# A mixer and mixture-of-experts trunk: the first job's rows by one product, the third lane's first expert unbranched, norm sums over channel tiles on VectorE, the final scaling on ScalarE

## The edit

- The first job's rows come from a product with the one-hot places as the weights, 512 columns at a time, and stand untransposed in PSUM; ScalarE copies them to the tile of gathered rows, and the transposes that all later jobs use follow. The index table comes after these transposes.
- The queue no longer waits for the third lane's weights, reads its first expert and branches on it. That expert is 1, as loaded.
- The layernorm's four channel tiles are added on VectorE in two instructions for each mean, and one matmul is left for each. The norm's later parts move one step back. Two of three splits leave GpSimd for VectorE, and convolution taps move from steps 24 to 31 to steps 32 to 39.
- At the end VectorE multiplies by the gain and ScalarE by the inverse root; the first tile's two halves are loaded by a DMA each.
- TensorE does products that nothing reads ("busy") in three waits: 13 before the first projection, 18 before the rows of the second norm are transposed, 19 before the ranks.
- The first half of the first low part is made after the first scaling of h, and the two row products wait for their own half of the adaLN sums only.

New semaphores are left out of the diff.

```diff
--- before
+++ after
...
@@ -393,8 +395,9 @@
                 place(s0 + l, ("lev", qd, l))
             for n, x_ in enumerate(("x1", "x2", "x3", "x4", "x5")):
                 place(s0 + NLEV + 1 + n, (x_, qd))
-        for n in range(4):
-            place(40 + n, ("ln", n))
+        for n, s0 in enumerate((40, 42, 43, 44)):
+            place(s0, ("ln", n))
+        place(41, ("lnq",))
         O_NORM, O_SPLIT = {}, {}
         for qd in range(2):
             x4_step = at_step[("q", 4 * qd + 3)] + 1 + NLEV + 4
@@ -403,12 +406,12 @@
                 O_SPLIT.setdefault(x4_step + 3 + max(0, h - 1), []).append((qd, h))
         gn = chunks.index(("ga", 0))
 
-        POOL_SPLITS = [steps[at_step[z]][2] + 1 for z in (("q", 4), ("q", 6), ("gb", 6))]
+        POOL_SPLITS = [steps[at_step[z]][2] + 1 for z in (("gb", 6),)]
 
         tap_order = [(w, ct) for ct in range(CT) for w in range(5)]
         tap_order += [(w, ct) for w in range(5, CW) for ct in range(CT)]
         tap_at = {tap: i for i, tap in enumerate(tap_order)}
-        taps = {(4, 12): 5, (12, 16): 4, (16, 24): 3, (24, 32): 4, (32, 36): 2, (36, 40): 1}
+        taps = {(4, 12): 5, (12, 16): 4, (16, 28): 3, (28, 32): 2, (32, 40): 3}
         conv_upto, total_taps = {}, 0
         for (s0, s1), n in taps.items():
             for q in range(s0, s1):
@@ -520,16 +523,7 @@
             sp.wait_ge(s_lg, TT)
             for c in (4, 5):
                 expert_load(sp, 1, 2, c)
-            for c in range(6):
-                sp.wait_ge(s_er[2][c], 16)
             sp.wait_ge(s_jb, 1)
-            e2 = sp.value_load(jobs_i[0:1, 2 * MAXR:2 * MAXR + 1], min_val=0, max_val=NE - 1)
-            with sp.If(e2 == 1):
-                for c in range(6):
-                    expert_load(sp, e2, 2, c, 16)
-            with sp.Else():
-                for c in range(6):
-                    expert_load(sp, e2, 2, c)
             last = last_round(sp)
 
             with sp.Fori(1, last + 1) as r:
@@ -547,10 +541,12 @@
                             expert_load(sp, now[s], s, c)
 
             sp.wait_ge(s_ys, last * (16 * LANES) + (16 * LANES + 16))
-            for tt in range(TT):
+            sp.dma_start(fin[0][:, 0, :], y_dram[0:P, :]).then_inc(s_fl0, 16)
+            sp.dma_start(fin[0][:, 1, :], y_dram[T:T + P, :]).then_inc(s_fl[0], 16)
+            for tt in range(1, TT):
                 sp.dma_start(fin[tt][:, :, :], y_dram.rearrange("(c a p) d -> a p c d", c=2, p=P)[tt]).then_inc(s_fl[tt], 16)
             for tt in range(TT):
-                sp.wait_ge(s_fo, tt + 1)
+                sp.wait_ge(s_fa, 3 * tt + 3)
                 sp.dma_start(out[P * tt:P * (tt + 1), :], fin[tt][:, 0, :]).then_inc(s_out, 16)
             sp.wait_ge(s_out, 16 * TT)
 
@@ -563,6 +559,10 @@
                 pe.matmul(outap, a_hi, b_lo, start=False, stop=False)
                 return pe.matmul(outap, a_lo, b_hi, start=False, stop=last)
 
+
+            def busy(bank, count):
+                for _ in range(count):
+                    pe.matmul(bank[:, 0:P], ident, ident, start=True, stop=True)
 
             pe.wait_ge(s_par, 16 * 2)
 
@@ -602,6 +602,7 @@
             ada_columns(0)
             ada_rows(1, 1)
             ada_columns(1)
+            busy(ha[:, 3, :], 13)
             pe.wait_ge(s_lf, 1)
             for k in range(4):
                 pe.wait_ge(s_hl, k + 1)
@@ -709,19 +710,15 @@
                     mm.then_inc(s_x5, 1)
 
             def layernorm_part(n):
+                pe.wait_ge(s_l0, 2 * n + 2)
                 if n == 0:
-                    pe.wait_ge(s_cv, CW * CT)
                     pe.wait_ge(s_st, 16)
-                else:
-                    pe.wait_ge(s_la, 1)
-                for ct in range(CT):
-                    mm = pe.matmul(pp[:, 512 * n:512 * n + 512], mean_c, (usq if n else acc)[:, ct, :],
-                                   start=(ct == 0), stop=(ct == CT - 1))
+                mm = pe.matmul(pp[:, 512 * n:512 * n + 512], mean_c, usq[:, 0, :], start=True, stop=True)
                 mm.then_inc(s_l1, 1)
 
             def rows_part(n):
 
-                pe.wait_ge(s_aa, 16 * 4)
+                pe.wait_ge(s_aa, 32 + 32 * n)
                 if n:
                     pe.wait_ge(s_rw, 1)
                 else:
@@ -772,6 +769,8 @@
                             layernorm_part(what[1])
                     elif what[0] == "row":
                         rows_part(what[1])
+                    elif what[0] == "lnq":
+                        pass
                     else:
                         quad_part(*what)
 
@@ -799,6 +798,7 @@
                                        h2T[:, kb, P * tt:P * tt + P], start=(h == 0), stop=(h == 1))
                 mm.then_inc(s_lg, 1)
 
+            busy(pp[:, 512:1024], 18)
             h2_transpose(0)
             h2_transpose(1)
             logits(0)
@@ -814,6 +814,7 @@
                                start=True, stop=True)
             mm.then_inc(s_sT, 1)
 
+            busy(ha[:, 3, :], 19)
             pe.wait_ge(s_dv, 1)
             pe.matmul(pp[:, 576:640], tri, rt[:, 20, :], start=True, stop=False)
             pe.wait_ge(s_cu, 2)
@@ -821,31 +822,32 @@
             pe.matmul(pp[:, 640:656], ones, rt[:, 25, 48:64], start=True, stop=True).then_inc(s_rk, 1)
 
             pe.wait_ge(s_p1, 1)
-            for kb in range(KT):
-                q = P * (kb % (KT // GT)) + JS * (kb // (KT // GT))
-                for tt in range(TT):
-                    mm = pe.matmul(pp[:, q:q + JS], h2_t[:, tt, P * kb:P * kb + P], place0[:, tt, :],
+            for tt in range(TT):
+                for i in range(GT):
+                    mm = pe.matmul(pp[JS * i:JS * i + JS, 0:DG_], place0[:, tt, :], h2_t[:, tt, DG_ * i:DG_ * i + DG_],
                                    start=(tt == 0), stop=(tt == TT - 1))
-            mm.then_inc(s_xp, 1)
-
-            pe.wait_ge(s_oh1, 1)
-            pe.wait_ge(s_oj, 1)
-            for c in range(2 * TT):
-                for i in range(GT):
-                    mm = pe.matmul(pp[JS * i:JS * i + JS, 704:704 + NPOS], slot1[:, c, :], job1[:, c, :],
-                                   start=(c == 0), stop=(c == 2 * TT - 1))
-            mm.then_inc(s_ix, 1)
-
-
-            def tokens(j):
-                pe.wait_ge(s_g, j * 16)
-                pe.wait_ge(s_he, j)
+            mm.then_inc(s_fr1, 1)
+
+            def table():
+                pe.wait_ge(s_oj, 2)
+                for c in range(2 * TT):
+                    for i in range(GT):
+                        mm = pe.matmul(pp[JS * i:JS * i + JS, 704:704 + NPOS], slot1[:, c, :], job1[:, c, :],
+                                       start=(c == 0), stop=(c == 2 * TT - 1))
+                mm.then_inc(s_ix, 1)
+
+            def tokens(j, first=False):
+                if first:
+                    pe.wait_ge(s_xc, 1)
+                else:
+                    pe.wait_ge(s_g, j * 16)
+                    pe.wait_ge(s_he, j)
                 for c in range(KT // GT):
                     mm = pe.transpose(pp[:, P * c:P * c + P], xg[:, P * c:P * c + P], ident)
                 mm.then_inc(s_xp, 1)
 
             def ff_half(r, s, c, out_ps):
-                pe.wait_ge(s_er[s][c], r * 16 + (32 if s == 2 else 16))
+                pe.wait_ge(s_er[s][c], r * 16 + 16)
                 w = expert_view(s, c)
                 for k in range(4):
                     kb = 4 * (c % 2) + k
@@ -900,6 +902,8 @@
                 if not first:
                     down(j - 1, back, (s - 1) % LANES, second)
 
+            tokens(0, True)
+            table()
             for s in range(LANES):
                 lane(s, 0, s, 0, s == 0, s == 1)
             last = last_round(pe)
@@ -1050,6 +1054,7 @@
                     act.activation(osq[:, 0, :], ha[:, 0, :], ACT.Sqrt, scale=1024.0, bias=eps32[:, 0:1]).then_inc(s_rt, 1)
                 elif what == ("ln", 0):
                     act.wait_ge(s_ld, 1)
+                    act.wait_ge(s_l1, 1)
                     act.activation(usq[:, :, :], acc[:, :, :], ACT.Square).then_inc(s_la, 1)
                 elif what == ("ln", 1):
                     act.wait_ge(s_l1, 2)
@@ -1117,7 +1122,9 @@
                     act.wait_ge(s_up, j)
                 act.activation(heT[:, :, :].rearrange("p c n -> p (c n)"), pp[:, 0:DG_], ACT.Copy).then_inc(s_he, 1)
 
+            act.wait_ge(s_fr1, 1)
             act.wait_ge(s_h2w, 16 * TT)
+            act.activation(xg[:, :], pp[:, 0:DG_], ACT.Copy).then_inc(s_xc, 1)
             tokens_out(0, True)
             act.wait_ge(s_jb, 1)
             for s in range(LANES):
@@ -1133,13 +1140,16 @@
 
 
             for tt in range(TT):
-                act.wait_ge(s_f2, tt + 1)
+                act.wait_ge(s_f2, 2 * tt + 2)
                 if tt:
-                    act.wait_ge(s_fa, 2 * tt - 1)
+                    act.wait_ge(s_fa, 3 * tt - 1)
```

(63 more changed lines are left out.)

## What the kernel has to compute

```python
mod = silu(c) @ w_ada + b_ada                      # sh1, sc1, g1, sh2, sc2, g2
h = modulate(rmsnorm(x, norm_mix_g), sh1, sc1)
proj = h @ w_in                                    # q, fz, i, og, ca, cb, gate_a, gate_b
o = rmsnorm(hgrn2(q, fz, i), onorm_g) * silu(og)   # gated linear recurrence, 8 heads
u = ca * sigmoid(cb)
u = causal_depthwise_conv(u, conv_w, width=31) + conv_b
u = silu(layernorm(u, ln_g, ln_b))                 # over 512 channels
merged = sigmoid(gate_a) * (o @ w_o_hgrn) + sigmoid(gate_b) * (u @ w_o_conv)
x = x + g1 * (merged @ w_out)
h = modulate(rmsnorm(x, norm_ffn_g), sh2, sc2)
# mixture of experts: 16 experts, 2 for each token, both of one group of 4
e_idx, w = route(h @ w_router, router_bias)
for e in range(16):
    y += comb[:, e] * (silu(h @ w_gate[e]) * (h @ w_up[e])) @ w_down[e]
out = rmsnorm(x + g2 * y, final_norm_g)
```

## Baseline

| what | value |
|---|---|
| time, median of 3 executions (lowest to highest) | 904.59 us (904.37 to 907.53) |
| the profiled execution | 904.35 us |
| its span, first to last instruction | 902.5 us |
| mean granted TensorE clock | 0.961 |
| busy: TensorE matmul, VectorE, ScalarE, GpSimd | 824.0, 477.9, 201.3, 154.3 us |
| DMA moved | 191.59 MB, mean 212 GB/s |

### Profiler output for the unedited kernel

One profiled execution on the slowest core, in us unless ns is written; L12 is line 12 of the kernel. 1 busy time (PEld: TensorE's weight loads), 2 busy tenths in 40 slices (PEclk: granted clock), 3 DMA queues, 4 the chain that ended last, 5 costly groups with the idle time before them and its releaser, 6 DMA issues.

```text
span 902.5 us, 14265 instructions
## 1 busy us (share of the span) xinstructions
PE 824.0 (91%) x5704; PEld 603.4 (67%) x5704; DVE 477.9 (53%) x632; ACT 201.3 (22%) x260; POOL 154.3 (17%) x202
## 2 busy tenths in 40 slices
PE   2799999999989999999999997799999989999970
PEld 0478889888789877778887896755555445555530
DVE  3538998995998846878787264511111111111116
ACT  4341211223322135522222523000000000000012
POOL 0000222221723200500000000022222122222220
PEclk9899999999989999999999998599999999999995
DMA  9913221222121311467774939779699999999316
GB/s 314 366 45 106 94 94 53 90 66 75 47 79 64 94 47 47 137 208 253 247 244 132 380 132 388 305 274 364 240 399 387 400 394 400 346 393 342 134 38 274
DMA packets 102315, 191.59 MB, mean 212 GB/s; under 512 B 4259, under 2 KB 41395, under 8 KB 102269
## 3 DMA queue, kind: packets, MB, share of 16 engines
q1 hardware_dynamic: 89150, 160.79, 49.1%
q10 hardware_dynamic: 9168, 19.40, 6.4%
q0 software_dynamic: 3952, 10.76, 3.3%
HBM read 182.55 MB, written 10.49 MB: 214 GB/s over the span
## 4 chain that ended last, share of the span: by engine, by line
PE 79%; DVE 8%; SPq 4%; DMA 4%; issue 3%; ACT 2%; ACTq 0%; DVEq 0%; POOL 0%; POOLq 0%
PE proj L854 17%; PE proj L562 14%; PE proj L563 13%; PE proj L564 13%; PE ha L890 8%; SPq L454 3%; DVE acc L1339 3%; PE pp L663 2%; DMA w_raw<-in_w_in 2%; PE pp L827 2%; DMA ew<-in_w_gate 1%; PE pp L844 1%; SPq L473 1%; DVE ada_acc L1444 1%; PE ha L876 1%
## 5 line engine op out<-in xcount | busy, mean ns | idle before, releaser
L854 PE MATMUL proj<-ew,heT 128*64 128x256 f32 x1536 | 176.6, 383 | 5.9 <-DMA ew<-in_w_gate 3.2
L854 PEld LDWEIGHTS proj<-ew,heT 128*64 128x64 f32 x1536 | 108.4, 138 | 72.8 <-issue 17.2
L562 PE MATMUL proj<-h_hi,w_hi 128*128 128x512 f32 x368 | 147.6, 401 | 8.3 <-DVE h_lo L1218 7.8
L564 PE MATMUL proj<-h_hi,w_lo 128*128 128x512 f32 x368 | 144.8, 393 | 0.0
L563 PE MATMUL proj<-h_lo,w_hi 128*128 128x512 f32 x368 | 144.7, 393 | 0.0
L1339 DVE SCALAR_TENSOR_TENSOR acc<-u_t,cols_t,acc 128x512 f32<-128x512 f32 x120 | 98.2, 865 | 0.6
L890 PE MATMUL ha<-ew,aT 128*64 128x512 f32 x384 | 87.9, 599 | 1.5 <-DVE aT L1686 0.9
L562 PEld LDWEIGHTS proj<-h_hi,w_hi 128*128 128x128 f32 x368 | 70.0, 190 | 27.6 <-issue 13.0
L1177 DVE TENSOR_TENSOR w_lo<-w_raw,w_hi 128x2048 fp32r<-128x2048 f32 x33 | 75.6, 2291 | 16.1 <-ACT w_hi L935 16.0
L935 ACT ACTIVATE w_hi<-w_raw 128x2048 fp32r<-128x2048 f32 x36 | 68.7, 1909 | 68.5 <-PE proj L564 48.7
L564 PEld LDWEIGHTS proj<-h_hi,w_lo 128*128 128x128 f32 x368 | 69.8, 190 | 14.9
(11 more groups left out here) (247 smaller groups left out, 1249.8 us busy)
## 6 DMA issues: line engine op xcount, KB each, us to landing
ew<-in_w_gate SPq DMA_DIRECT2D x32, 1024.0 KB
ew<-in_w_up SPq DMA_DIRECT2D x32, 1024.0 KB
ew<-in_w_down SPq DMA_DIRECT2D x32, 1024.0 KB, 14.8
w_raw<-in_w_in SPq DMA_DIRECT2D x28, 1024.0 KB, 5.1
ada_p<-in_w_ada ACTq DMA_DIRECT2D x16, 1024.0 KB, 5.2
ada_w<-in_w_ada SPq DMA_DIRECT2D x8, 1024.0 KB, 13.2
w_raw<-in_w_o_hgrn SPq DMA_DIRECT2D x4, 1024.0 KB, 5.2
w_raw<-in_w_out SPq DMA_DIRECT2D x4, 1024.0 KB, 10.0
```

Source lines behind the costliest of these rows:

```text
L562: pe.matmul(outap, a_hi, b_hi, start=first, stop=False)
L564: return pe.matmul(outap, a_lo, b_hi, start=False, stop=last)
L854: mm = pe.matmul(out_ps[JS * i:JS * i + JS, 0:FG], heT[:, c_, JS * j_:JS * j_ + JS], w[:, k, FG * i:FG * i + FG], start=(kb == 0), stop=(k ...
```

## Timing with the edit

Change in run time: -1.6%.

The changed kernel took 891.86 us (median; 889.84 to 892.82) against 906.06 us (904.37 to 908.27) for the kernel before on the same chip. The ratio is 0.9839, with a 95% interval from 0.9807 to 0.9871: 14 us, 1.6%, less. The span of the profiled execution fell from 902.5 to 888.0 us, and the mean granted clock rose from 0.961 to 0.975.

What follows compares the result with a forecast made beforehand. TensorE was taken to bound the kernel nearly everywhere. Gains of 10 us around the first job, 3.5 in the mixer, 3 at the end and about 2 in the first stage sum to 18.5 us: 886 us, between 879 and 892.

Steps and rivals of the forecast that it cites:

- The main cause: First job's rows: a product taking some 5 us instead of 13.91, plus about 1.3 us copy and transposes, leaves about 8 us.
- the second job's rows: Job stage: these rows are gathered later than they can be used, which costs 1 us.
- The busy products: Two waits at second norm and routing: a raised clock for transposes, ranks and first gate gives an estimated 3 us.
- The first stage: Start of the kernel: an earlier scaling and a warm clock gain about 2 us.
- The moved taps: Mixer, 240 to 257 us: taps moved away relieve VectorE by 3 us, may press later steps by up to 2 us.
- The layernorm: Mixer: three quarters of the means' matmuls go, 5 us; about 2.5 us come back as TensorE waits for VectorE's adds.
- The end: Kernel's end: two waits for ScalarE, 0.85 and 1.17 us, go and the first load is halved: 3 us.
- The unbranched queue: Job stage: no longer branching on the job table takes nothing from the chain.

## Review

### Why the prediction was right in the total, and where its steps were wrong

**The main cause.** The kernel became 14 us faster mainly because the first job's rows come by a shorter product. In the kernel before, 64 instructions, each with its own load of 128 by 128 weights and only 64 columns to stream, took 13.91 us; now 16 instructions with 512 columns take 5.35 us, and a copy and four transposes of about 1.3 us follow. With the old product alone put back in the changed kernel, it took 900.34 us and not 891.86: 8.5 us of the 14.2. Part of this is the clock. The granted clock fell to 0.50 at the start of either product, behind the short waits of the ranks; it was back at 0.87 in the last 1.4 us of the new one, and stayed 0.50 for 15 us with the old one, whose 64 instructions would take some 7 us at full clock by an estimate from its first ones. The prediction said 8 us for this step; it was right, and so was the reasoning that from the first job on the chain goes from job to job on TensorE, so that an earlier first job is an earlier end. The prediction also set 1 us against that for the second job's rows, which are gathered later than they can be used; TensorE waited 0.6 us for them. Of what was gained up to the second job (11.2 us from the last output step on) 1.9 us were lost again before the last scatter, 1.6 of them in 32 matmuls behind the wait for weights near 700 us, which took 5.29 us at a falling clock and 3.67 before.

**The busy products** were to give 3 us by a higher clock for the transposes of the second norm, the ranks and the first gate. Without the two sets of them in the norm and the routing the second job's gate started 2.7 us later, by the trace; the medians, 894.29 against 891.86 us, say 2.4 us and are less sure. The waits were long enough for them: at the second norm 18 products took 4.18 us and TensorE waited 0.5 us more. The size was right, and one of the places was not: the first gate took 7.11 us with them and without, and the first job's product gained in its stead (5.35 against 6.05 us). The Trainium skill, "TensorE: Matmul & The Clock Gate", section "What's actually happening", says that the clock is gated by how busy TensorE has been. The transposes agree: 16 took 3.68 us after the idle wait and 2.29 us after the busy products. The old product does not, if busy is what the profile records as busy: behind it the granted clock was still 0.50 after 12.94 busy us of 13.00, and there the measurement decides.

**The first stage** gave 3.0 us where 2 were forecast. By the two traces 1.2 us came from the earlier scaling and split, as the first projection began at 30.89 and not 32.08 us, and 1.8 us from the clock, as its 24 matmuls took 5.66 and not 7.49 us. No run took this apart.

**The moved taps** were to give 3 us and cost up to 2 later: 1 us net. That term was mis-sized. With the splits and the taps of before the changed kernel took 895.67 us, with the splits alone 891.23: 4.4 us by the medians, which come from different groups of runs, and 3.7 us by the traces (6.7 gained before the first level of the second four heads, 2.9 given back by the last output step). A likely reason, from the trace and not from a run of its own, is that GpSimd's work had held VectorE up in that stretch. The timeline of the kernel before (VectorE's taps, then GpSimd's work beside them):

```profile
231.35 2.70 DVE L1339 SCALAR_TENSOR_TENSOR acc<-u_t,cols_t,acc 128x512 f32<-128x512 f32 x4
...
235.18 5.89 DVE L1339 SCALAR_TENSOR_TENSOR acc<-u_t,cols_t,acc 128x512 f32<-128x512 f32 x4
...
243.49 8.76 DVE L1339 SCALAR_TENSOR_TENSOR acc<-u_t,cols_t,acc 128x512 f32<-128x512 f32 x4
```

```profile
233.43 5.09 POOL L1751 TENSOR_TENSOR w_lo<-w_raw,w_hi 128x2048 fp32r<-128x2048 f32 x1
243.06 2.99 POOL L1782 TENSOR_TENSOR o_t<-o_t,og_t 128x512 f32<-128x512 f32 x2 [4.54 <-DVE o_t L1425]
246.01 5.03 POOL L1751 TENSOR_TENSOR w_lo<-w_raw,w_hi 128x2048 fp32r<-128x2048 f32 x1
```

Four taps take 2.70 us, but 5.89 and 8.76 us beside GpSimd's work. The second set fits a tap that stands still until the split ends at 238.52 us, and then four at 0.68 us each (to 241.2 us; the trace has 241.1). The Trainium skill, "SBUF — State Buffer", section "SBUF: two separate sides", says that VectorE and GpSimd share a port pair as an exclusive lock for a whole instruction, where the VectorE instruction has two inputs in SBUF and GpSimd's reads SBUF; this set of taps agrees. That moving the splits away was what helped was my rival theory, and it fell: with them back on GpSimd and the taps moved, the kernel was as fast (891.23 us), and two taps beside a split still took 4.74 us. With fewer taps there TensorE waited for no copy of q all the same. That VectorE would be pressed later was right in kind, and its size of 2 us was near the 2.9.

**The layernorm** was to gain 2.5 us net: 5 us of matmuls less, 2.5 us given back in one wait. This is the step that failed. With its means by four matmuls again and the norm's parts at their old steps, the kernel took 885.58 us, 6.3 us less than as changed; 4.3 us of that are lost in the mixer by the traces. The one wait was sized about right, at 2.2 us, though VectorE's additions stood behind three taps and a split of 2.3 us and not only behind its evacuation of that step. Left out were the waits behind it and the clock. The later parts of the norm moved one step back, where their inverse root, 3.35 us on VectorE, and the products behind it, 2.5 us, came ahead of the recurrence's own inverse root of 3.35 us. TensorE's wait for that rose from 0.7 to 1.9 us, and other waits behind it, for VectorE and GpSimd, from 1.3 to 3.5 us. And the clock fell behind the first two waits, so that matmuls started 0.43 us apart and not 0.23 until it rose again: the granted clock was 0.83 from 315 to 325 us and 0.90 from 350 to 367 us, and 1.00 throughout with the means by four matmuls. In all, TensorE waited 7.6 us between 300 and 400 us, against 2.0 us, and granted clocks of 0.96 and 0.97 over the two halves of that stretch are some 3.5 us more, by an estimate from these; together this is 9 us against the 5.1 us of matmuls that went. The run put means and steps back together, so how much each is worth alone stays open.

What this step cost hung on the taps. From the first level of the recurrence's second four heads to VectorE's first instruction of the last output step the kernel before took 287.4 us. With the new layernorm and the taps of before it took 287.3 us, with both changed 290.2 us (with the two splits on either engine), and with the moved taps and the old layernorm 285.9 us. These kernels differ in small things besides, but beside the taps of before the new layernorm was worth about nothing, and beside the moved ones, three of which now stood right ahead of its additions, it cost 4.3 us. The prediction priced the two apart.

**The end** was to gain 3 us from two waits of VectorE for ScalarE (0.85 and 1.17 us) and from halving the first load. It lost 0.8 us in the profiles. This step failed, too. The waits did go. But VectorE's sums for the last tile became its eleventh instruction instead of its tenth, and ScalarE scaled the third tile first (1.15 us) before it squared the last. The timeline of ScalarE in the changed kernel's last microseconds:

```profile
881.05 1.15 ACT L1152 ACTIVATE fin<-fin,nst 128x1024 f32<-128x1024 f32 x1 [1.26 <-DVE nst L1733]
882.11 1.04 ACT L1146 ACTIVATE fsq<-fin 128x1024 f32<-128x1024 f32 x1
...
883.79 1.15 ACT L1152 ACTIVATE fin<-fin,nst 128x1024 f32<-128x1024 f32 x1 [0.23 <-DVE nst L1733]
```

Halving the load brought the first sum 1.3 us nearer to the load's issue (3.7 us against 5.0), but VectorE then waited for the second tile's load in six of the seven profiles with halved loads, by 0.4 to 2.0 us. With the order of before put back at the end it waited 2.0 us, and the kernel took 890.81 us, not told apart from the changed one. So my later theory, that the order alone had cost 2 us, did not hold beside these loads: the order of before was then 0.7 us shorter, from the second tile on. The stretch less that wait is 19.1 us, the 19.0 us of the kernel before, so what the order is worth depends on when the load lands. That the loads' number or order made the second one late is argued, not shown: no run put the loads back.

**The unbranched queue** was said to take nothing from the chain, and it did not: with the branch back the next weights were asked for 3.2 us later, and the wait for weights near 700 us ended at the same time.

In the sum, 18.5 us were forecast and 14.2 us came: the time of 891.86 us lay at the upper edge of the range of 879 to 892 us. Two steps were wrong by nearly 7 us (the layernorm, 2.5 us gained against 4.3 lost) and 4 us (the end). The taps and the first stage, being worth more than forecast, hid part of it, and that the total still fell in the range was luck.

### What to carry to other kernels

When a small product has many weight loads with few columns each, ask whether the other operand can be the weights: 16 instructions of 512 columns replaced 64 of 64 columns, for 8.5 us. Before giving an engine work that the bottleneck will wait for, list what stands ahead of it in that engine's own order at that step: saving 5.1 us of matmuls cost 4.3 us net, since the additions stood behind taps and a split, and two long reciprocals came close together. Price changes to one engine's order together: the same additions cost about nothing where fewer taps stood ahead of them. And count the clock with each new wait of TensorE of 2 us or so, not only the wait.

### What the runs showed of the hardware

The granted clock can stay at half while TensorE is busy without a gap. With the old product (64 instructions of 64 columns, each with its own weight load) put back in the changed kernel, it fell to 0.50 at the start of the product, behind waits of 0.2 to 0.8 us, and stayed there from 564 to 579 us, with matmuls recorded for 12.94 of the product's 13.00 us and weight loads for 12.82 us; the busy products ahead of it did not prevent that. It fell in the same place ahead of the new product (512 columns in each instruction), and was 1.00 again when that ended.

Whether the clock falls in a wait differs between profiles with nearly the same wait. At the waits for weights near 700 us, the longest 3.0 to 4.1 us, the 32 matmuls behind took 3.67 us in two profiles (the kernel before, and the changed kernel with its layernorm means by four matmuls again) and 5.3 to 6.5 us in the other six.

A split of 128 by 2048 elements took 4.6 to 5.1 us on GpSimd and 2.3 us on VectorE. VectorE's taps beside one took as long as if they had stood still until it ended (5.89 us for four, against 2.70), while two VectorE instructions with one of their inputs in PSUM took their usual 0.68 us each beside the same split.
